# Even layer: more of the gating and of the time mixing's preparation placed between the blocks of the input projection

### What does this kernel compute?

```python
pa, pb = split_cols(h @ P['e_w_in'][j], [2 * A_W, P_B])          # 1024 and 1792 columns
# A: chunk_mixer
z = jax.nn.gelu(pa); u, v = z[..., :A_W], z[..., A_W:]
v = layer_norm(v, ln_g, ln_b)
s = jnp.einsum('gts,bnsgc->bntgc', jnp.tril(ws), vp) + bs.T[:, :, None]   # per chunk of 128
ya = u * s
# B: rwkv_mixer
prev = jnp.concatenate([shift0[:, None], pb[:, :-1]], 1)
pm = pb + (prev - pb) * mu                                       # token shift
r, w_lo, k, v, a_lo, g_lo = split_cols(pm, [...])
w = -jax.nn.softplus(-(w0 + jnp.tanh(w_lo) @ wB)) - 0.5
decay = jnp.exp(-jnp.exp(w))
a = jax.nn.sigmoid(a0 + a_lo @ aB)
g = jax.nn.sigmoid(g_lo) @ gB
kk = hs(k * k_k)
kk = kk * lax.rsqrt(jnp.sum(kk * kk, -1, keepdims=True) + 1e-12)
k = k * (1.0 + (a - 1.0) * k_a)
y, S_last = rwkv_scan(S0, r, decay, k, v, kk, a)                 # chunked on TensorE in the kernel
```

### What does the change do?

The blocks are computed in another order: A's v and u tiles, then the two lora and gate tiles, r, the first three k tiles, v, and the last k tile at the end. A's steps stand one block apart (column sums of the squares behind block 7 instead of 8, transposes behind 11 and 12 instead of 14 and 16, mixing behind 13 and 14 instead of 18 and 20). Twelve token shifts instead of nine are done between the blocks; with them the copies of the last tokens (`SHO`), tile by tile. Behind blocks 16 to 19 TensorE computes the rates of one tile each, with their lora weights loaded earlier to another place; ScalarE applies the sigmoids, VectorE multiplies and squares k and runs the decay's running sum tile by tile. Behind the last block the gate's products start after one VectorE pass, their eviction is in four parts, and GpSimd scales k tile by tile. Buffers change places (`RDs`, `KIs`, `RESET`, `AK`, `WS`), and the load of the samples' state is issued later.

```diff
-EIN_TILES = [4, 5, 6, 7, 0, 1, 2, 3, 20, 21, 8, 9, 10, 11, 18, 19, 16, 17, 12, 13, 14, 15]
-EARLY = list(range(8, 16)) + [18]
-REST = (9, 8, 5, 6, 7)
+EIN_TILES = [4, 5, 6, 7, 0, 1, 2, 3, 20, 21, 8, 9, 10, 11, 12, 13, 14, 16, 17, 18, 19, 15]
+EARLY = list(range(8, 20))
+REST = (7, 11)
...
         def ein_act(act):
             def after(it, c):
+                if c == 7:
+                    act.wait_ge(S("a_products"), 2)
+                    nc.scalar.activation(two(A_MU), pair(6), ACT.Sqrt, bias=eps[:, 0:1], scale=1.0 / AW).then_inc(S("a_acted"), 1)
...
-                if c == 9:
-                    act.wait_ge(S("a_products"), 2)
-                    nc.scalar.activation(two(A_MU), pair(6), ACT.Sqrt, bias=eps[:, 0:1], scale=1.0 / AW).then_inc(S("a_acted"), 1)
...
+                if 16 <= c < 20:
+                    rates_act(act, c - 16, c < 19)
+                if c >= 20:
+                    key_act(act, c - 20)
...
         def ein_pe(pe):
-                if c == 8:
+                if c == 7:
                     pe.wait_ge(S("a_squares"), 1)
...
-                if c == 14:
+                if c == 11:
                     pe.wait_ge(S("cst_in"), 16)
                     pe.wait_ge(S("a_normed"), 1)
...
-                if c == 16:
+                if c == 12:
                     pe.wait_ge(S("a_rows"), 1)
...
-                if c == 18:
+                if c == 13:
                     pe.wait_ge(S("a_rows"), 2)
...
-                if c == 20:
+                if c == 14:
                     pe.wait_ge(S("a_out"), 1)
...
+                if 16 <= c < 20:
+                    rates_pe(pe, c - 16)
...
         def ein_dve(dve, link):
+                if 17 <= c < 20:
+                    key_dve(dve, c - 17, SHIFTS * (EARLY.index(c - 3) + 1))
+                if c >= 18:
+                    decay_dve(dve, c - 18)
...
         def shift_dve(dve, k, n):
+            nc.vector.tensor_copy(SHO[:, k, 0:1], s[:, TP - 1:TP]).then_inc(S("b_mixed"), 1)
+            nc.vector.tensor_copy(SHO[:, k, 1:9], sq[:, :, LS - 1]).then_inc(S("b_mixed"), 1)
...
+        def key_dve(dve, k, mixed):
+            dve.wait_ge(S("b_mixed"), mixed)
+            nc.vector.tensor_scalar(KI[:, k, :], K[:, k, :], G("k_k", k), None, ALU.mult).then_inc(S("b_kk"), 1)
+            dve.wait_ge(S("b_kk"), 2 * k + 1)
+            nc.vector.tensor_tensor(RD[:, k, :] if k < 3 else K3SQ, KI[:, k, :], KI[:, k, :], ALU.mult).then_inc(S("b_kk"), 1)
+
+        def decay_dve(dve, k):
+            dve.wait_ge(S("stored"), STORED["cv"])
+            dve.wait_ge(S("cst_in"), 64)
+            dve.wait_ge(S("b_sig"), 2 * k + 3)
+            nc.vector.tensor_tensor_scan(LC[:, k, :], RESET, KD[:, k, :], 0.0, ALU.mult, ALU.add).then_inc(S("b_scan"), 1)
+
         def b_pre_dve(dve, link):
             taken(G_EIN)(dve)
...
+            shift_dve(dve, REST[0], n)
+            key_dve(dve, 3, SHIFTS * (n + 1))
             dve.wait_ge(S("b_scan"), 4)
             nc.vector.tensor_tensor(KD, LC, KD, ALU.subtract).then_inc(S("b_before"), 1)
+            shift_dve(dve, REST[1], n + 1)
             dve.wait_ge(S("b_root"), 1)
             for h in range(2):
                 c = slice(h * HT, (h + 1) * HT)
                 nc.vector.reciprocal(KNR[:, c], KN[:, c]).then_inc(S("b_kk"), 1)
+            dve.wait_ge(S("b_sig"), 14)
+            dve.wait_ge(S("b_decay"), 1)
+            link(nc.vector.tensor_tensor(BI, BI, RD, ALU.mult))
+            dve.wait_ge(S("consts_set"), 8)
+            nc.vector.tensor_tensor(KIs, K, RD, ALU.mult).then_inc(S("b_ready"), 1)
             dve.wait_ge(S("b_products"), 6)
-            link(nc.vector.tensor_tensor(flat(KI), all_banks, flat(KI), ALU.mult))
...
+            nc.vector.tensor_tensor(flat(KI), all_banks, flat(KI), ALU.mult).then_inc(S("b_kk"), 1)
+            dve.wait_ge(S("b_kk"), 11)
             link(nc.vector.tensor_tensor(BI, BI, KI, ALU.mult))
...
+        def rates_act(act, k, both):
+            act.wait_ge(S("b_products"), k + 1)
+            act.wait_ge(S("b_mixed"), SHIFTS * (EARLY.index(14 + k if both else 13) + 1))
+            nc.scalar.activation(two(KD[:, k, :]), pair(4), ACT.Sigmoid, bias=G("w0", k)).then_inc(S("b_sig"), 1)
+            if both:
+                nc.scalar.activation(two(BI[:, k, :]), pair(6), ACT.Sigmoid, bias=G("a0", k)).then_inc(S("b_sig"), 1)
...
+        def rates_pe(pe, k):
+            if k == 0:
+                pe.wait_ge(S("cst_in"), 48)
+                pe.wait_ge(S("a_out"), 2)
+            pe.wait_ge(S("b_sig"), 2 * k + 2)
+            for h in range(2):
+                for x in range(2):
+                    r = slice(64 * x, 64 * x + 64)
+                    mm = nc.tensor.matmul(ps[:, 4 + 2 * x + h, 0:HT], LORA_WA[k][r], WA[r, h * HT:(h + 1) * HT], start=True, stop=True)
+            mm.then_inc(S("b_products"), 1)
...
         def b_pre_pe(pe):
-            pe.wait_ge(S("b_before"), 2)
+            pe.wait_ge(S("b_kk"), 11)
             for k in range(4):
                 for h in range(2):
-                    mm = nc.tensor.matmul(ps[:, 2 * k + h, 0:HT], LORA[:, 512 + k * P:512 + (k + 1) * P],
+                    mm = nc.tensor.matmul(ps[:, 2 * k + h, 0:HT], LORA_G[:, k * P:(k + 1) * P],
                                           GL[:, h * HT:(h + 1) * HT], start=True, stop=True)
...
+                mm.then_inc(S("b_products"), 1)
```

More of the change, by code:

```diff
@@ L516, in roots @@
         def roots(n):
+            if n == 0:
+                return PM[:, 5, :], PM[:, 7, :]
             return (gate_rinv[:, 0, :], gate_rinv[:, 1, :]) if n in (2, 5) else (RMS, RINV)
@@ L567, in build @@
         A_VS = PMt[0:TS, 5 * T:5 * T + 512]
[L568 to L571, removed]
+        WS = PMt[:, 8 * T:8 * T + 512].rearrange("p (g t) -> p g t", g=4)
+        WSS = PMt[0:TS, 8 * T + 512:8 * T + 768].rearrange("p (g t) -> p g t", g=4)
+        BS = PMt[0:1, 8 * T + 768:8 * T + 1280]
+        BSS = PMt[0:1, 8 * T + 1280:8 * T + 1536]
+        LORA_WA = [m[:, 128 * k:128 * k + 128] for m in (other_state, SC[:, 13312:13568]) for k in range(2)]
         SH0 = carry[:, 0:14 * NS].rearrange("p (k b) -> p k b", k=14)
+        RESET = H[:, 7, :]
         OMU, OKA = carry[:, 112:126], carry[:, 126:130]
@@ L587, in after @@
                     nc.scalar.activation(A_U, A_U, ACT.Gelu_apprx_tanh).then_inc(S("a_acted"), 1)
-                if c == 9:
-                    act.wait_ge(S("a_products"), 2)
-                    nc.scalar.activation(two(A_MU), pair(6), ACT.Sqrt, bias=eps[:, 0:1], scale=1.0 / AW).then_inc(S("a_acted"), 1)
                 if c - 1 in EARLY:
                     act.wait_ge(S("out_taken"), c)
+                    if c == 16:
+                        act.wait_ge(S("a_out"), 2)
                     share_act(EIN_TILES[c - 1] - 8)
+                if c == 11:
+                    act.wait_ge(S("a_products"), 3)
+                    nc.scalar.activation(A_VT, ps[:, 4:8, :], ACT.Copy).then_inc(S("a_rows"), 1)
                 if c == 13:
-                    act.wait_ge(S("b_mixed"), 6)
+                    act.wait_ge(S("b_mixed"), SHIFTS * 2)
                     nc.scalar.activation(WA[0:64, :], WA[0:64, :], ACT.Tanh).then_inc(S("b_sig"), 1)
                     nc.scalar.activation(GL, GL, ACT.Sigmoid).then_inc(S("b_sig"), 1)
-                if c == 15:
-                    act.wait_ge(S("a_products"), 3)
-                    nc.scalar.activation(A_VT, ps[:, 4:8, :], ACT.Copy).then_inc(S("a_rows"), 1)
+                if 16 <= c < 20:
+                    rates_act(act, c - 16, c < 19)
+                if c >= 20:
+                    key_act(act, c - 20)
             scaled_high(act, G_EIN, 0, None, None, after)
@@ L653, in take_one @@
                 dve.wait_ge(S("block_done"), c + 1)
-                nc.vector.tensor_tensor(two(PJ[:, EIN_TILES[c], :]), pair(2 * (c % 2)), two(RINV), ALU.mult)\
+                nc.vector.tensor_tensor(two(PJ[:, EIN_TILES[c], :]), pair(2 * (c % 2)), two(roots(0)[1]), ALU.mult)\
                   .then_inc(S("out_taken"), 1)
@@ L662, in after @@
                     link(nc.vector.tensor_scalar(OKA, par[:, o:o + w], -1.0, 1.0, ALU.mult, ALU.add))
-                if c == 6:
+                if c == 5:
                     dve.wait_ge(S("a_products"), 1)
@@ L667, in after @@
                     link(nc.vector.tensor_tensor(A_V, A_V, bc(A_MU, 4), ALU.subtract))
+                if c == 6:
+                    nc.vector.tensor_tensor(A_SQ, A_V, A_V, ALU.mult).then_inc(S("a_squares"), 1)
                 if c == 7:
-                    nc.vector.tensor_tensor(A_SQ, A_V, A_V, ALU.mult).then_inc(S("a_squares"), 1)
-                if c == 9:
                     dve.wait_ge(S("cst_in"), 16)
@@ L674, in after @@
                     link(nc.vector.tensor_tensor(WSS, WSS, bc(C("upper")[0:TS, 0:TS], 4), ALU.mult))
-                if c == 10:
[L676 to L680, removed]
+                if c == 8:
+                    dve.wait_ge(S("a_acted"), 2)
```

(159 more changed lines are left out.)

2 lines of the change are left out of this document (removed).

### What does the profiler show before the change?

The page is one execution under the profiler, slowest core; times in us unless marked ns, Lnnn a source line. Parts: engine busy times, 40 slices in busy tenths (PEclk is TensorE's granted clock), DMA queues, the critical chain, the costliest instruction groups (busy, mean ns, idle before and its releaser), DMA issues.

```text
span 2551.0 us, 42358 instructions
## 1 busy us (share of the span) xinstructions
PE 2160.0 (85%) x17552; PEld 1930.3 (76%) x17552; DVE 1110.6 (44%) x1446; ACT 570.5 (22%) x819; POOL 202.0 (8%) x318
## 2 busy tenths in 40 slices
PE   7995994999899999999963566666699899999996
PEld 6993992897499999999962214453587699999995
DVE  3536336311344444323336489994321344444222
ACT  3223220210222222212103211111220232222111
POOL 0002211000000000000014501003210000000000
PEclk9986997999999999999987577787799999999998
DMA  3221000262422222222221303103353222222220
GB/s 140 70 68 38 4 4 20 75 239 91 173 67 75 82 82 82 79 89 87 74 66 60 90 0 102 52 27 85 109 209 141 87 67 83 82 82 89 76 83 38
DMA packets 73255, 208.33 MB, mean 82 GB/s; under 512 B 11352, under 2 KB 34040, under 8 KB 67360
## 3 DMA queue, kind: packets, MB, share of 16 engines
q1 hardware_dynamic: 56208, 143.50, 17.9%
q0 software_dynamic: 13584, 60.80, 6.5%
q10 hardware_dynamic: 3328, 2.10, 0.3%
HBM read 197.68 MB, written 8.67 MB: 81 GB/s over the span
## 4 chain that ended last, share of the span: by engine, by line
PE 74%; DVE 14%; issue 6%; ACT 2%; POOL 2%; POOLq 1%; DMA 1%; DVEq 0%; SPq 0%; ACTq 0%
PE ps L393 40%; PE ps L1694 11%; PE ps L884 5%; PE ps L336 5%; DVE SC L2070 3%; DVE SC L2067 3%; PE ps L545 2%; PE ps L1473 1%; PE ps L1455 1%; PE ps L1399 1%; PE ps L1397 1%; POOLq L2132 1%; DVE SC L1976 1%; DVE SC L1972 1%; PE ps L1945 1%
## 5 line engine op out<-in xcount | busy, mean ns | idle before, releaser
L393 PE MATMUL ps<-split 128*128 128x288 f32 x7632 | 1039.9, 299 | 69.1 <-DVE split L466 39.7
L393 PEld LDWEIGHTS ps<-split 128*128 128x128 f32 x7632 | 1034.8, 191 | 72.3 <-issue 59.6
L416 DVE TENSOR_TENSOR split<-ring,split 128x1024 fp32r<-128x1024 f32 (+1 forms) x191 | 246.5, 1292 | 651.7 <-ACT split L410 651.7
L410 ACT ACTIVATE split<-ring 128x1024 fp32r<-128x1024 f32 (+1 forms) x191 | 212.0, 1113 | 791.2 <-PE ps L393 522.5
L1694 PE MATMUL ps<-hidden_high,split 128*128 128x288 f32 x1408 | 248.2, 299 | 10.9 <-DVE split L416 10.9
L1694 PEld LDWEIGHTS ps<-hidden_high,split 128*128 128x128 f32 x1408 | 210.6, 191 | 11.3 <-issue 11.3
L1694 PE MATMUL ps<-hidden_low,split 128*128 128x288 f32 x704 | 152.4, 298 | 0.0
L336 PE MATMUL ps<-H,ring 128*128 128x288 f32 x512 | 124.9, 406 | 1.0 <-ACT H L347 1.0
L336 PEld LDWEIGHTS ps<-H,ring 128*128 128x128 f32 x512 | 97.1, 190 | 27.9 <-issue 1.2
L1694 PEld LDWEIGHTS ps<-hidden_low,split 128*128 128x128 f32 x704 | 115.1, 191 | 0.0
L2013 PE MATMUL ps<-PJ,SC 64*128 64x128 f32 (+3 forms) x64 | 20.5, 731 | 67.9 <-DVE SC L2080 41.5
(11 more groups left out here) (427 smaller groups left out, 2380.1 us busy)
## 6 DMA issues: line engine op xcount, KB each, us to landing
ring<-in_w_gu SPq DMA_DIRECT2D x88, 512.0 KB, 3.5
ring<-in_w_d SPq DMA_DIRECT2D x32, 704.0 KB, 4.1
PJ<-in_mk POOLq DMA_DIRECT2D x12, 1024.0 KB, 9.0
ring<-in_w_ein SPq DMA_DIRECT2D x22, 512.0 KB, 3.6
ring<-in_w_oin SPq DMA_DIRECT2D x17, 512.0 KB, 3.5
ring<-in_w_xk SPq DMA_DIRECT2D x16, 512.0 KB, 3.9
SC<-in_mv POOLq DMA_DIRECT2D x8, 1024.0 KB, 12.9
ring<-in_w_xv SPq DMA_DIRECT2D x16, 512.0 KB, 3.8
```

The lines of the kernel that those rows point to most:

```text
L393: mm = nc.tensor.matmul(ps[:, 2 * (o % 2) + h, 0:HT], lhsT[:, c % 2, w], rhs[:, kt, h * HT:(h + 1) * HT], start=(kt == 0 and n == 0), stop ...
L410: nc.scalar.activation(g.w_parts[0][:, c % 2, :], ring[:, b % SLOTS, 0:g.kt * P], ACT.Copy).then_inc(S("w_high"), 1)
L416: nc.vector.tensor_tensor(wl[:, c % 2, :], ring[:, (g.g0 + c) % SLOTS, 0:g.kt * P], wh[:, c % 2, :], ALU.subtract)\
```

### What were the times without the change?

| | |
|---|---|
| time, median of 3 runs | 2555.42 us (2552.2 to 2555.59) |
| the profiled execution: its time, its span | 2552.68 us, 2551.0 us |
| TensorE busy, share of the span | 2160.0 us, 85% |
| VectorE, ScalarE, GpSimd busy | 1110.6, 570.5, 202.0 us |
| the projection's split matmuls begin, its last block ends | 18.93 us, 199.27 us |
| the scan's first matmul | 247.40 us |
| six blocks in a row, from 94.50 us | 38.38 us |
| A's spatial mixing behind block 18 | 160.62 to 173.62 us |
| A's mixing of the sample tokens behind block 20 | 188.26 to 191.14 us |
| granted TensorE clock 100 to 160, 160 to 175, 224 to 240, 260 to 300 us | 1.00, 0.63, 0.50, 1.00 |
| VectorE: one take, one tile's shift (first two instructions), four decay scans, one pass over four tiles | 0.75, 0.93, 5.10, 2.56 us |

### Did it help?

New time over old: 0.9948, so faster.

| | before | after |
|---|---|---|
| time, median (runs) | 2552.57 us (8) | 2537.28 us (8) |
| lowest to highest | 2544.81 to 2555.59 | 2534.31 to 2542.88 |
| the profiled execution: time, span | 2552.68, 2551.0 us | 2540.27, 2538.5 us |
| first split matmul, end of the last block | 18.93, 199.27 us | 19.09, 198.61 us |
| the scan's first matmul | 247.40 us | 234.48 us |

The changed kernel takes 0.9948 of the time, 95% interval 0.9933 to 0.9962: about 13 us less (the means of the eight runs lie 13.3 us apart, the medians 15.3). In the two traces all of it lies ahead of the scan, and nearly all behind the projection's last block; the projection ends at about the same time although it now holds the rates.

A forecast was written before the change was run, and what follows sets the result against it. TensorE was taken to pace the blocks, a 48.1 us chain of waits to follow them; about 18 us removed there against about 5.5 added nets about 13, from 2555.4 to 2542.5 us. The range's ends are not given.

The forecast's parts named there:

- The rates cost the blocks about 5.5 us: In the projection's blocks: four groups of rate matmuls, 1.24 us each plus hand-over, add about 5.5 us on TensorE's path.
- VectorE keeps up: In the blocks of c 18 and 19: VectorE's load about 7 us against about 7.7, a block of slack, no stall.
- only come earlier: In the projection's blocks: the mix (12.6 us) and the sample's mix (2.9) move earlier, with no other change claimed.
- From the last block to the first reciprocal 22.5 us would become 11: Behind the last block: shifts, loads, rates, key multiplies, squares and sums shrink from 22.5 to about 11 us, saving about 11.5.
- The gate's earlier products and divided eviction: Ahead of the scan: products start 5.2 us sooner, after one VectorE pass; eviction in four exposes about 1.5 us less.
- The 8.25 us of issue behind the last block: Right behind the last block: 8.25 us of issue, read as five shifts and their loads, within the 22.5 us.
- The other side: In blocks behind rate groups: low clock costs 7 us more, new waits stall TensorE 10 or 12; time about 2561 us.

### Why was the prediction right, and where its terms were not?

The change made the kernel about 13 us faster: it takes 0.9948 (0.9933 to 0.9962) of the time, by medians of eight runs 2537.3 against 2552.6 us. About 13 us were forecast, from 2555.4, a median of three runs, to 2542.5. The main cause is the chain between the projection's last block and the scan, 48.1 us before and 35.9 after. That the sum came out as forecast is luck, for two misses cancel: this stretch gave 12.3 us instead of 18, and the blocks, which should have grown by 5.5, did not grow (180.3 us before, 179.5 after). The 12.3 us are known to about 2 us, since a second trace of the kernel before has a stretch of 50.3 us.

1. *The rates cost the blocks about 5.5 us, and VectorE keeps up: right.* Each group takes 1.17 us and the block behind it 6.58 instead of 6.38, together 5.5; TensorE was busy for 47.59 of the 47.60 us from 151.0 us on, so nothing stalled it. With the rates alone put back behind the last block, that block ended 5.6 us sooner and the stretch behind it was 5.1 us longer, so the scan began at 234.05 instead of 234.48 us, and the time stayed (0.9949 and 0.9948 of the kernel before). Of the stretch's 12.3 us these 5 were bought at full price.

2. *The mixing, put at 12.6 us, and that of the sample tokens "only come earlier": this step failed.* The mixing took 13.0 us before and became faster, 8.56 us, and the blocks behind the two mixings lost less: 6.3 us in all. Before, the granted clock fell to 0.52 about 3 us into it; after, it was 1.00. With the steps of mixer A alone moved in the kernel before, the mixing took 8.55 us and the last block ended at 193.35 instead of 199.27 us. A second trace of the unchanged kernel again had 13.3 us, and five traces with the mixing at the new place have 8.55 to 9.66 us, so it was not the luck of one execution. In the traces this pays for the rates. The times do not show it: with A's steps alone moved the kernel took 0.9997 (0.9982 to 1.0012) of the time of the kernel before, where 6 us less were expected. Why the place matters stays open: one block later in the changed kernel the mixing took 11.4 us.

3. *From the last block to the first reciprocal 22.5 us would become 11: mis-sized, it became 16.0.* Two terms account for it. VectorE's eight-column shift took 3.36 us instead of 0.23, because GpSimd multiplied k tiles at the time; and the column sums took 6.36 us instead of 4.05, at a granted clock of 0.63 instead of 1.00. Before, the rates ran on TensorE just ahead of the sums; after, TensorE had been idle for 8.92 us. With GpSimd's multiplications held until the norm's root was there, the shift took 0.23 us and the stretch 32.5 instead of 35.9 us; the time, 0.9935 (0.9913 to 0.9956) of the kernel before, is not told apart from the changed kernel's. The prediction had not considered what GpSimd does beside VectorE's small instructions, nor the clock of the sums once the rates were gone from there.

4. *The gate's earlier products and divided eviction would give 6.7 us: about right in sum.* From the reciprocal to the scan 25.6 us became 19.8, 5.8 less. All of it is the earlier start: the products began 11.9 instead of 17.9 us behind the reciprocal. The eviction showed 1.4 us less, but the products took 1.6 us longer (7.16 instead of 5.54), at a granted clock of 0.57 instead of 0.74. With this part alone undone the stretch was 4.9 us longer, and the time 0.9980 (0.9965 to 0.9994) of the kernel before instead of 0.9948. Of the parts tried alone it is the only one whose time is told apart from the changed kernel's, and only just.

5. *The 8.25 us of issue behind the last block were read as five shifts with their loads: the loads set them, but only just.* With A's steps alone moved, the chain names the loads that GpSimd issues there, and the rates began 10.5 us behind the last block although VectorE's shifts had ended 1.6 us before. In the kernel before the last shift ended at 208.12 us and the rates began at 208.62. With the rates behind the last block but their weights loaded earlier, they began after 0.8 us.

6. *The other side, a low clock in every block behind a rate group: not seen.* The granted clock from 151 to 198.6 us was 1.00, and those blocks took 6.58 us.

The parts do not add up exactly: each was undone alone, and the clock differs from trace to trace. What is left of the stretch, 2 to 3 us (4 to 5 by the second trace of the kernel before), is put to the earlier shifts, squares and loads by difference alone; that was not tried by itself and is not shown.

### What carries over to other kernels?

A step that leaves a thin chain for a stage whose engine is already full costs there what it saved: the rates' 5.1 us became 5.5. What paid was to shorten the chain itself (one VectorE pass instead of three ahead of the gate, 4.9 us), and an engine pair that had not been looked at took 3.4 us back in the trace. When a block of thin matmuls is moved, read its granted clock at the old place: a price taken from rows at 0.52 need not hold at the new one.

### What did the runs show of the hardware that was not expected?

A two-input VectorE instruction and a GpSimd multiplication did not share time here, they took turns by whole instructions: an eight-column instruction of 0.23 us took 3.36, until GpSimd's two multiplications of 1.39 us were over, and a multiplication started under a VectorE pass took 3.47 us. A copy of eight columns, which has one input, was held up as well (1.30 us instead of 0.16). Beside the reciprocals, which have one input too, nothing was lost: four multiplications, most of them beside the two reciprocals, took 5.49 us, and the reciprocals 3.75 us, as much as a reciprocal of as many columns with GpSimd idle earlier in the kernel. The Trainium skill, on the page "SBUF — State Buffer", section "Who interferes with whom", says that these two engines share a port pair as an exclusive lock and that a VectorE instruction with two SBUF inputs contends with a GpSimd instruction that reads SBUF; by that rule, the traces agree, except for the copy, which has one input and is not covered by it.

The same mixing, 40 matmuls with TensorE busy throughout, took 13.0 and 13.3 us behind block 18, 11.4 behind block 14, and 8.55 to 9.66 us behind block 13 in five traces. The difference is the granted clock: eight of its matmuls took 1.09 us at 2.4 GHz and 2.01 us at 1.2 GHz. It fell in every one of these places, within the mixing or behind it; what moved was when it fell and for how long.
